# A layer with expert lookup on one core: gathered transfers of 64 tokens with two picks each, and outputs on two column groups of TensorE

## The edit

Every tile of 128 tokens is now treated as two halves of 64 tokens. A transfer holds two picks of one half: picks 0 to 7 in partitions 0 to 63 and picks 8 to 15 in partitions 64 to 127. Of the 16 transfers of a head, eight belong to each half; their number and size stay as they were. The coefficient matrix becomes 128x64 (two stacked diagonals, which also sum the two picks). The two matmuls of a transfer write to different partitions of PSUM, and so to different column groups of the array: the first 512 columns of the token go to partitions 0 to 63, the last 512 to partitions 64 to 127, of one bank for each half of the tile. The matmuls of the next chunk's front are issued after every second transfer, with a credit of up to 6 us instead of 4. VectorE writes indices, gates and the normalized tokens in pieces of 64 partitions, for both partition halves; ScalarE reads the result in four pieces. Four small copies that duplicated the 64-token tile's inputs are gone.

```diff
+def side_of(G, o):
+    return (G - first_slot(o)) % picks_of(o) // HALF
...
-    dg = put("dg", [P, DIAGS, P])
+    dg = put("dg", [P, DIAGS, TS])
-    xn2c = put("xn2c", [P, D])
+    xn2c = put("xn2c", [P, 2, D])
...  TensorE
+                last_with = {side_of(G, o): G for G in range(first_slot(o), first_slot(o + 1))}
                 for G in range(first_slot(o), first_slot(o + 1)):
+                    ab = side_of(G, o)
                     pe.wait_ge(g.diag_ok, G + 1)
                     alone(pe)
                     for half in range(2):
-                        ins = nc.tensor.matmul(acc[0:rows, 512 * half:512 * (half + 1)], dg[:, G % DIAGS, 0:rows],
+                        ins = nc.tensor.matmul(psC[TS * half:TS * (half + 1), ab, :], dg[:, G % DIAGS, :],
                                                ring[:, G % RING, D + 512 * half:D + 512 * (half + 1)],
-                                               start=False, stop=(G == first_slot(o + 1) - 1))
+                                               start=False, stop=(G == last_with[ab]))
                     ins.then_inc(g.slot_free, 1)
-                    credit = min(credit + rate, 4.0)
-                    while credit > 0:
+                    credit = min(credit + rate, 6.0)
+                    while credit > 0 and G % 2:
...  ScalarE
-                            nc.scalar.activation(dg[:, (G + k) % DIAGS, 0:rows], one[:, 0:rows], ACT.Copy,
+                            nc.scalar.activation(dg[:, (G + k) % DIAGS, :], fold[:], ACT.Copy,
-                nc.scalar.activation(xs[0:rows, o % KEEP, :], acc[0:rows, :], ACT.Copy).then_inc(g.x3_ok, 1)
+                for lo in range(0, rows, TS):
+                    for half in range(2):
+                        ins = nc.scalar.activation(xs[lo:lo + TS, o % KEEP, 512 * half:512 * (half + 1)],
+                                                   psC[TS * half:TS * (half + 1), lo // TS, :], ACT.Copy)
+                ins.then_inc(g.x3_ok, 1)
...  VectorE
+        def quarters(u):
+            n = rows_of(UNITS[u][0])
+            for lo in range(0, n, TS):
+                for k in range(2):
+                    at = HALF * (lo // TS)
+                    yield slice(lo, lo + TS), slice(HALF * k, HALF * (k + 1)), slice(TS * k, TS * (k + 1)), slice(at, at + HALF)
...
-                v.scalar_tensor_tensor(idxu[:, s], pick[:, 0], float(NKEY), pick[:, 1], ALU.mult,
-                                       ALU.add).then_inc(g.idx_ok, 1)
+            for tok, pk, to, at in quarters(u):
+                ins = v.scalar_tensor_tensor(idxu[to, s, at], pick[tok, 0, pk], float(NKEY), pick[tok, 1, pk], ALU.mult, ALU.add)
+            ins.then_inc(g.idx_ok, 1)
...
-                v.tensor_scalar(gw[:, s], expt[:], gate_sum[:, 2:3], None, ALU.mult).then_inc(g.gw_ok, 1)
+            for tok, pk, to, at in quarters(u):
+                ins = v.tensor_scalar(gw[to, s, at], expt[tok, pk], gate_sum[tok, 2:3], None, ALU.mult)
+            ins.then_inc(g.gw_ok, 1)
...
-                own(v.scalar_tensor_tensor(xn2c[:], xs[:, o % KEEP, :], rstd2[:, o:o + 1], gffn[:], ALU.mult, ALU.mult))
+                for lo in range(0, rows, TS):
+                    for to in range(0, P, TS):
+                        ins = v.scalar_tensor_tensor(xn2c[to:to + TS, lo // TS, :], xs[lo:lo + TS, o % KEEP, :],
+                                                     rstd2[lo:lo + TS, o:o + 1], gffn[lo:lo + TS], ALU.mult, ALU.mult)
+                own(ins)
```

More of the change, by code:

```diff
@@ L295, in build @@
     psC = ctx.enter_context(nc.psum_tensor("psC", [P, 2, 512], F32))
-    acc = psC[:, :, :].rearrange("p a n -> p (a n)")
     S = {}
@@ L305, in build @@
     names = """par_in s5s_in s5_in dbc_in gffn_in su_out ut_in sy_out ya_in m1_out cx_out zero_out m3_out h0_in
-      keys_in spill_out dup_in st_out wg_in
+      keys_in spill_out st_out wg_in
       xnT_tr used m1_tr k_mm gate_mm xn2_tr sc_mm slot_free xn3_tr ple_mm gate3_mm
@@ L654, in _ @@
                 pe.wait_ge(g.x2_ok, o + 1)
-                for half in range(2):
-                    nc.tensor.matmul(acc[0:rows, 512 * half:512 * (half + 1)], ident[0:rows, 0:rows],
-                                     xs[0:rows, o % KEEP, 512 * half:512 * (half + 1)], start=True, stop=False)
+                for lo in range(0, rows, TS):
+                    for half in range(2):
+                        nc.tensor.matmul(psC[TS * half:TS * (half + 1), lo // TS, :], ident[lo:lo + TS, lo:lo + TS],
+                                         xs[lo:lo + TS, o % KEEP, 512 * half:512 * (half + 1)], start=True, stop=False)
+                last_with = {side_of(G, o): G for G in range(first_slot(o), first_slot(o + 1))}
                 for G in range(first_slot(o), first_slot(o + 1)):
+                    ab = side_of(G, o)
                     pe.wait_ge(g.diag_ok, G + 1)
@@ L868, in softmax_exp @@
             sc.wait_ge(g.l2_top, u + 1)
-            nc.scalar.activation(expt[:], top[:], ACT.Exp, bias=gate_sum[:, 0:1],
-                                 accum_out=gate_sum[:, 1:2])
-            nc.scalar.activation(gate_sum[:, 3:4], gate_sum[:, 0:1], ACT.Copy).then_inc(g.l2_exp, 1)
+            n = rows_of(UNITS[u][0])
+            nc.scalar.activation(expt[0:n], top[0:n], ACT.Exp, bias=gate_sum[0:n, 0:1],
+                                 accum_out=gate_sum[0:n, 1:2])
+            nc.scalar.activation(gate_sum[0:n, 3:4], gate_sum[0:n, 0:1], ACT.Copy).then_inc(g.l2_exp, 1)
         sc.wait_ge(g.clear_ok, 1)
@@ L876, in _ @@
         softmax_exp(0)
+        sc.wait_ge(g.fold_ok, 1)
         for p in PARTS:
@@ L879, in _ @@
             for _, o, rows in p.tiles:
-                one = ident if rows == P else fold
                 for h in range(HEADS):
@@ L1247, in choose_best @@
             half, i, h = place(u)
-            own(v.tensor_tensor(cand[:], sv[:, half, i, h, 0, :].unsqueeze(2).broadcast_to([P, TOPK, TOPK]),
-                                sv[:, half, i, h, 1, :].unsqueeze(1).broadcast_to([P, TOPK, TOPK]), ALU.add))
+            n = rows_of(UNITS[u][0])
+            own(v.tensor_tensor(cand[0:n], sv[0:n, half, i, h, 0, :].unsqueeze(2).broadcast_to([n, TOPK, TOPK]),
+                                sv[0:n, half, i, h, 1, :].unsqueeze(1).broadcast_to([n, TOPK, TOPK]), ALU.add))
@@ L1250, in choose_best @@
             alone(ve)
-            own(v.max(top[:, 0:8], cand[:]))
+            own(v.max(top[0:n, 0:8], cand[0:n]))
             alone(ve)
-            own(v.match_replace(crep[:], top[:, 0:8], cand[:], BELOW))
+            own(v.match_replace(crep[0:n], top[0:n, 0:8], cand[0:n], BELOW))
             alone(ve)
-            own(v.max(top[:, 8:16], crep[:]))
-            own(v.tensor_scalar(gate_sum[:, 0:1], top[:, 0:1], -1.0, None, ALU.mult))
-            v.tensor_copy(gate_sum[:, 2:3], top[:, 0:1]).then_inc(g.l2_top, 1)
+            own(v.max(top[0:n, 8:16], crep[0:n]))
@@ L1259, in choose_places @@
+            own(v.tensor_scalar(gate_sum[0:n, 0:1], top[0:n, 0:1], -1.0, None, ALU.mult))
+            v.tensor_copy(gate_sum[0:n, 2:3], top[0:n, 0:1]).then_inc(g.l2_top, 1)
         def choose_places(u):
[L1260 to L1267, removed]
+            n = rows_of(UNITS[u][0])
+            cf, rf = cand[0:n].rearrange("p a b -> p (a b)"), crep[0:n].rearrange("p a b -> p (a b)")
+            v.max_index(pos[0:n, 0:8], top[0:n, 0:8], cf)
@@ new lines, in choose_places @@
+            own(v.max_index(pos[0:n, 8:16], top[0:n, 8:16], rf))
+            v.tensor_scalar(pab[0:n, 0], pos[0:n], 4, None, ALU.logical_shift_right)
+            own(v.tensor_scalar(pab[0:n, 1], pos[0:n], 15, None, ALU.bitwise_and))
+            own(v.tensor_copy(pabf[0:n], pab[0:n]))
+            own(v.tensor_tensor(hot[0:n], pabf[0:n].unsqueeze(3).broadcast_to([n, 2, TOPK, TOPK]),
+                                iota[0:n].unsqueeze(1).unsqueeze(1).broadcast_to([n, 2, TOPK, TOPK]), ALU.is_equal))
@@ L1271, in choose_rows @@
             s = u % 2
[L1272 to L1279, removed]
-                v.scalar_tensor_tensor(idxu[:, s], pick[:, 0], float(NKEY), pick[:, 1], ALU.mult,
-                                       ALU.add).then_inc(g.idx_ok, 1)
+            n = rows_of(UNITS[u][0])
+            own(v.tensor_tensor(hot[0:n], hot[0:n], si[0:n, half, i, h].unsqueeze(2).broadcast_to([n, 2, TOPK, TOPK]),
+                                ALU.mult))
+            own(v.tensor_reduce(pick[0:n], hot[0:n], AX.X, ALU.add))
+            for tok, pk, to, at in quarters(u):
+                ins = v.scalar_tensor_tensor(idxu[to, s, at], pick[tok, 0, pk], float(NKEY), pick[tok, 1, pk], ALU.mult, ALU.add)
+            ins.then_inc(g.idx_ok, 1)
             ve.wait_ge(g.idx_ok, u + 1)
@@ L1285, in weigh @@
             s = u % 2
+            n = rows_of(UNITS[u][0])
             ve.wait_ge(g.l2_exp, u + 1)
-            own(v.reciprocal(gate_sum[:, 2:3], gate_sum[:, 1:2]))
+            own(v.reciprocal(gate_sum[0:n, 2:3], gate_sum[0:n, 1:2]))
             if u >= 2:
```

(19 more changed lines are left out.)

## The program it belongs to

```python
def block(tb):
    q = (tb @ w_q).reshape(PEER_BLOCK, PEER_HEADS, 2, KEY_HALF)
    s = jnp.einsum('thsk,hsnk->thsn', q, sub_keys).astype(F32)
    sv, si = lax.top_k(s, PEER_TOPK)
    ...
    top_s, pos = lax.top_k(cand, PEER_TOPK)
    idx = jnp.take_along_axis(cidx, pos, axis=-1)
    g = jax.nn.softmax(top_s, axis=-1)
    u = u_tab[idx]
    act = jax.nn.gelu(jnp.einsum('thkd,td->thk', u, tb).astype(F32))
    coef = (g * act).astype(tb.dtype)
    v = v_tab[idx]
    return jnp.einsum('thk,thkd->td', coef, v)
...
x = x + peer(rms_norm(x, g_ffn), ...)
gate = jax.nn.sigmoid(rms_norm(x, g_ple) @ w_ple_gate)
x = x + ((p @ w_ple) * gate)
```

## The kernel as it stood

| what | value |
|---|---|
| time, median of 3 runs | 3916.75 us (3907.65 to 3922.3) |
| span of the profiled execution | 3906.8 us |
| the profiled execution's own time | not listed apart from its span |
| busy: PE / DVE / ACT / POOL | 88% / 61% / 36% / 38% of the span |
| indirect transfers of the ring | 1088, 1140.92 MB in their queue, 73.8% of 16 engines' span |
| other transfers | 183.69 MB, 13.7% of 16 engines' span |
| chain of waits | PE 46%, DMA 22%, issue 14%, DVE 6% |

### Profiler output for the unedited kernel

The page is one execution under the profiler, slowest core; times in us unless marked ns, Lnnn a source line. Parts: engine busy times, 40 slices in busy tenths (PEclk is TensorE's granted clock), DMA queues, the critical chain, the costliest instruction groups (busy, mean ns, idle before and its releaser), DMA issues.

```text
span 3906.8 us, 36437 instructions
## 1 busy us (share of the span) xinstructions
PE 3446.0 (88%) x9956; PEld 1711.3 (44%) x9956; DVE 2401.4 (61%) x5809; ACT 1419.1 (36%) x3752; POOL 1482.1 (38%) x1493
## 2 busy tenths in 40 slices
PE   7899969898899999978898899999968889887786
PEld 5565534444455445523454455445523333332222
DVE  7610375676555567866678555568856556666674
ACT  2410123354444332333344444342323444333343
POOL 0500024475333333344365334343345334445542
PEclk8989989999999999999999999999999999999998
DMA  5443259999999999999999899999999889999995
GB/s 164 133 122 116 94 217 385 358 333 353 355 371 370 403 384 379 343 415 420 356 358 372 343 401 399 407 398 382 353 418 421 313 301 370 421 398 421 421 392 226
DMA packets 246889, 1326.94 MB, mean 340 GB/s; under 512 B 53264, under 2 KB 66192, under 8 KB 106640
## 3 DMA queue, kind: packets, MB, share of 16 engines
q0 software_dynamic: 156672, 1140.92, 73.8%
q1 hardware_dynamic: 90016, 183.69, 13.7%
HBM read 1305.87 MB, written 18.25 MB: 339 GB/s over the span
## 4 chain that ended last, share of the span: by engine, by line
PE 46%; DMA 22%; issue 14%; DVE 6%; POOL 3%; ACT 2%; SPq 2%; POOLq 0%; DVEq 0%; ACTq 0%
PE psC L662 27%; DMA ring<-in_uv,idxu 18%; PE psF L359 13%; DVE ring L1385 3%; PE psF L553 2%; PE psF L631 2%; POOL ring L1458 2%; SPq L1510 1%; DMA wr<-w_m 1%; DMA o_y<-xn 1%; PE psF L622 1%; DMA sy<-yg 1%; ACT dg L901 1%; PE psF L577 1%; ACT coef L894 1%
## 5 line engine op out<-in xcount | busy, mean ns | idle before, releaser
L662 PE MATMUL psC<-ring,dg 128*128 128x512 f32 (+1 forms) x4352 | 2057.4, 607 | 331.1 <-ACT dg L901 330.7
L1458 POOL DMA_INDIRECT ring<-in_uv,idxu x1088 | 1303.8, 1198 | 2218.2 <-PE psC L662 1570.4
L1385 DVE CUSTOM_DVE_ANT_0 ring<-ring,xn2c 128x1024 f32<-128x1024 f32 x1088 | 1322.2, 1227 | 932.4 <-DMA ring<-in_uv,idxu 922.6
L662 PEld LDWEIGHTS psC<-ring,dg 128*128 128x128 f32 (+1 forms) x4352 | 804.3, 190 | 1326.6 <-issue 1234.8
L890 ACT ACTIVATE act<-dot 128x2 f32<-128x2 f32 x544 | 110.4, 203 | 1515.0 <-DVE dot L1385 1513.8
L359 PE MATMUL psF<-xnT,wr 128*128 128x384 f32 (+1 forms) x1728 | 573.3, 472 | 3.2 <-DVE V L1150 1.8
L359 PEld LDWEIGHTS psF<-xnT,wr 128*128 128x128 f32 x1728 | 330.8, 192 | 264.8 <-issue 114.5
L901 ACT ACTIVATE dg<-ident,coef 128x128 f32<-128x128 f32 x1024 | 367.7, 395 | 140.1 <-PE psC L662 138.7
L894 ACT ACTIVATE coef<-act,gw 128x1 f32<-128x1 f32 x1088 | 261.2, 287 | 17.8
L359 PE MATMUL psF<-xn2T,wr 128*128 128x384 f32 (+1 forms) x768 | 255.0, 470 | 1.2 <-ACT xn2T L812 1.2
L890 ACT ACT_TABLE_LOAD x147 | 188.6, 1283 | 22.5 <-DVE dot L1385 20.0
(11 more groups left out here) (255 smaller groups left out, 2317.3 us busy)
## 6 DMA issues: line engine op xcount, KB each, us to landing
wr<-in_w_wq SPq DMA_DIRECT2D x48, 512.0 KB, 6.9
ring<-in_uv,idxu POOLq DMA_INDIRECT x1088, 9.6
wr<-in_w_xb SPq DMA_DIRECT2D x24, 512.0 KB, 7.8
wr<-in_w_gb SPq DMA_DIRECT2D x24, 512.0 KB, 5.8
wr<-w_m SPq DMA_DIRECT2D x24, 512.0 KB, 7.9
wr<-in_w_ga SPq DMA_DIRECT2D x24, 512.0 KB, 7.5
wr<-in_w_gp SPq DMA_DIRECT2D x24, 512.0 KB, 6.5
wr<-in_w_yb SPq DMA_DIRECT2D x24, 512.0 KB, 7.1
```

Source lines behind the costliest of these rows:

```text
L662: ins = nc.tensor.matmul(acc[0:rows, 512 * half:512 * (half + 1)], dg[:, G % DIAGS, 0:rows], ring[:, G % RING, D + 512 * half:D + 512 * (h ...
L1385: ins = v.tensor_tensor_reduce(ring[:, G % RING, 0:D], ring[:, G % RING, 0:D], xn2c[:], 1.0, 0.0, ALU.mult, ALU.add, dot[:, G % TOPK:G % T ...
L1458: pool.indirect_dma_start(out=ring[:, G % RING, :], out_offset=None, in_=a["uv"], in_offset=bass.IndirectOffsetOnAxis(ap=idxu[:, u % 2, k: ...
```

## On the chip

New time over old: 0.9711, so faster.

The changed kernel takes 3800.56 us (median, 3797.41 to 3803.93) against 3912.2 us for the kernel before measured beside it: a ratio of 0.9711, 95% interval 0.9684 to 0.9737, so 2.9% or 112 us faster. The span of its profiled execution is 3796.4 us.

A forecast was written before the change was run, and what follows sets the result against it. The prediction took TensorE and the DMA transfers to bound the lookup almost equally. From 3917 us it took 140 for faster transfers and added 15 for VectorE: about 3790 us, range 3700 to 3900.

The forecast's parts named there:

- TensorE and the transfers bound the lookup almost equally: In the lookup: TensorE spends 2057.4 us on 1088 transfers, while the DMA engines are at 0.96 to 1.01.
- GpSimd's 1570 us of waiting for slots: In the lookup before the change: GpSimd waits 1570 us for a slot that TensorE has not yet freed.
- the transfers take over as the limit: In the lookup after the change: most of the TensorE time saved becomes idle time, and the transfers set the limit.
- some 700 us of TensorE time: In the lookup's matmuls: 0.65 us less TensorE time for each of 1088 transfers, some 700 us.
- The lift of the transfers: In the lookup: remaining DMA headroom speeds transfers by 3 to 6% over some 3,300 us, 100 to 200 us, taken as 140.
- Five steps of 0.43 us for two transfers: In the lookup's matmuls: two transfers in a row need about five steps of 0.43 us in place of eight.
- VectorE's pieces: Extra small operations per head and passes per tile on VectorE: under 90 us, nearly all in idle time; 15 us charged.
- The way to slower: On TensorE: column groups do not overlap, shape changes cost, longer front bursts hold slots; about 3970 us, slower at 0.10.
- Its price for a change between the two shapes: On TensorE: each change between the two matmul shapes costs an estimated 0.05 us.
- the front's smaller packets: In lookup stretches with a front: its smaller packets keep open part of the gap between 378 and 412 GB/s.

## Afterwards

### Why the prediction came out as it did

**The main cause.** The two matmuls of a transfer run at the same time on two column groups of TensorE. With both put on one column group, and all else of the change kept, the kernel took 3965.91 us, 1.6% more than before the change; with them on two groups it takes 3800.56 us, 2.9% less than before. TensorE's busy time for these matmuls fell from 2057.4 to 1308.5 us. In the trace the two matmuls of a transfer are four instructions. Their weights are loaded in pairs, 0.43 us apart, and the eight instructions of two transfers take 1.94 us; on one group, eight take 3.65 us. The Trainium skill, page "TensorEngine Tiling (Array Packing)", section "Key Properties", says that different tiles of the array can load weights and multiply in parallel; the trace agrees.

**That TensorE and the transfers bound the lookup almost equally** fits the runs. Halving the columns of these matmuls in the kernel before, with nothing of the change in it, gave 3793.47 us, 2.8% less than before and as much as the change. Shortening them to a quarter after the change gave 3784.96 us, at most 16 us less than the changed kernel. So TensorE's time was worth 110 to 120 us, and is worth nearly nothing beyond that. One of the signs that the forecast read does not tell which of the two binds: GpSimd's 1570 us of waiting for slots that TensorE had not yet freed were still 1344 us after the change, and 1479 us with the columns cut to a quarter. TensorE is the last to use a slot, so this wait is put down to it also when the slot was filled late. What relieving the transfers alone would have given in the kernel before was not measured.

**That the transfers take over as the limit** was right. The forecast let some 700 us of TensorE time go and only 140 us come out at the end. The busy time of these matmuls fell by 749 us and that of all TensorE by 595 us (3446.0 to 2851.5); most of the difference is time in which they overlapped neighbouring matmuls, 187 us before and 43 us after. The time fell by 112 us, and the span of the profiled execution by 110 us. The remaining 484 us became idle time of TensorE, most of it before these matmuls: 753.7 us in place of 331.1. Moving a quarter fewer bytes in each transfer took the changed kernel to 3433.09 us, so it is the transfers' throughput that holds it at 3800 us.

**The lift of the transfers, 3 to 6% of some 3,300 us, taken as 140 us,** was the right size. The six tiles with a front beside them became 4.0% shorter (98.0 of 2431.0 us), and the two with the embedding part 1.9% (13.4 of 721.0 us), 111 us together. That the forecast of 3790 us is only 11 us off is in part luck: 140 us was a choice between 100 and 200, and the 15 us charged for VectorE, of which no run shows anything, made up for half of what that was too high.

**Five steps of 0.43 us for two transfers** was mis-sized: there are four. The forecast let only the second instruction of one half run beside the first of the other. The trace shows the pair starting together, with four weight loads within 0.23 us, and the eight instructions of two transfers done in 1.94 us. At the full clock throughout, that would have taken an estimated 2057.4 - 1088 x 0.97 = 1000 us from these matmuls (0.97 us is half of the 1.94). It took 749, because the granted clock fell from 0.963 to 0.867 in the mean: of the groups of eight instructions, 358 ran at the full clock (1.94 us in the median), 55 at half of it (3.68 us) and 114 at both (3.36 us). None of this reached the time, as TensorE no longer bound.

**VectorE's pieces, under 90 us, 15 of them charged,** were a little more in busy time: 2506.3 against 2401.4 us, 105 us more. A small operation on the gates takes 0.26 us, where 0.15 was taken. The charge of 15 us cannot be seen: the changed kernel is 7 us above the kernel of before that only had its columns halved, and against the kernel before each was measured beside, the two are the same (0.9711 and 0.9718).

**The way to slower** did not come about, as the groups do overlap; its time, 3970 us, is near the 3965.91 us of the kernel with both matmuls on one group. Its price for a change between the two shapes, an estimated 0.05 us that no row gave, was too low. In the kernel before, four instructions of the accumulating matmuls and four of the front's followed each other without a gap, 3.01 us from one round to the next:

```profile
1180.42 1.88 PE L662 MATMUL psC<-ring,dg 128*128 128x512 f32 x4
1182.14 1.45 PE L359 MATMUL psF<-xnT,wr 128*128 128x384 f32 x4
1183.43 1.88 PE L662 MATMUL psC<-ring,dg 128*128 128x512 f32 x4
```

In the kernel with both matmuls on one group, eight and eight take 6.36 us (1181.17 to 1187.53) where two such rounds would be 6.02:

```profile
1181.17 2.85 PE L363 MATMUL psF<-xnT,wr 128*128 128x384 f32 x8
1183.95 3.65 PE L669 MATMUL psC<-ring,dg 128*64 128x512 f32 x8
1187.53 2.85 PE L363 MATMUL psF<-xnT,wr 128*128 128x384 f32 x8
```

That is 0.34 us for two changes of shape, 0.17 us each. These changes are a likely part of the 60 us by which that kernel is slower than before, but were not isolated. Issuing the changed kernel's front matmuls after every transfer, and so changing shape more often, took 3793.55 us, no more than the changed kernel: where TensorE has time to spare, the changes cost nothing that the time shows. The Trainium skill, in the same section "Key Properties" of the page "TensorEngine Tiling (Array Packing)", says that changing the tiling mode, not just the tile, drains TensorE; the trace agrees, with the 0.17 us for each change.

**That the front's smaller packets keep the rate below that of a stretch without a front** is likely but not isolated: after the change it is 398 against 421 GB/s. With TensorE's sums cut to a quarter a like stretch moved 399, so these sums are not what holds it. The DMA engines were nearly as busy, 0.98 against 1.01, and moved less. Over the whole changed kernel, the packets of the ring's transfers, with rows of 8 KB, moved 1140.92 MB in 74.2% of the 16 engines' 3796.4 us, which makes 405 GB/s of busy time; those of the other transfers, 2.0 KB in the mean, moved 183.30 MB in 13.7%, which makes 352 GB/s. The packets' size alone was not varied.

### What to carry to other kernels

Where two resources are nearly full at once, the gain of relieving one is the headroom of the other: read the DMA share and the GB/s of a stretch in which the relieved engine does not bind, and take the sum from there, not from the saved busy time. A wait that a profile puts down to the last user of a buffer does not show that this user binds. Matmuls whose output needs only 64 partitions can be put on two column groups and run at the same time, if consecutive ones go to different groups: here eight float32 instructions took 1.94 us that way and 3.65 us on one group. Cutting the columns of the suspected matmuls, before and after a change, is a cheap way to see what that engine's time is worth at either end.

### What the runs showed of the hardware

In these runs, TensorE was granted a lower clock where it waited more. In a stretch of the changed kernel without a front, where TensorE was busy for 151 of 250 us, 0.80 of the full clock was granted on average; the kernel before, busy for 196 of 250 us, had 1.00, and the changed kernel with its sums cut to a quarter, busy for 61, had 0.53. Within such a stretch of the changed kernel, groups of eight instructions with waits between them took 1.94 us, then 3.14, then 3.68:

```profile
3443.41 1.94 PE L669 MATMUL psC<-ring,dg 128*64 128x512 f32 x8 [1.54 <-ACT dg L909]
3448.38 3.14 PE L669 MATMUL psC<-ring,dg 128*64 128x512 f32 x8 [3.03 <-ACT dg L909]
3453.34 3.68 PE L669 MATMUL psC<-ring,dg 128*64 128x512 f32 x8 [1.82 <-ACT dg L909]
```

The granted clock was 1.00 during the first group and 0.50 during the third, that is 2.4 and 1.2 GHz, and it fell during the second. So an engine that was relieved by half gave some of it back, here 250 of an estimated 1000 us, and it cost nothing because the time no longer depended on this engine.

A pass of VectorE over 64 partitions took as long as one over 128. The four passes that write the normalized tokens of a tile (`xn2c`) took 5.17 us, 1.28 us each in the mean, where the single pass over twice the partitions took 1.29 us; here, cutting work into halves by partitions did not make the pieces shorter.
